# Filler products moved in front of the last token products, and two weight tiles and x's own rows fetched outside the ring

### Which function is being tuned?

```
h = rmsnorm(x); q_a,k_a,v_a,gr_a,r_a,q_b,f_b,i_b,r_b,m_a,m_b = split(h @ w_in)
o_a = gated_linear_attention(q_a, k_a, v_a, decay(gr_a), state_gla)    # gives the new state too
o_b = gated_linear_attention(silu(q_b), 1 - f, i_b, log f, state_hgrn) # f from f_b
o_a, o_b = rmsnorm per head * silu(r_a), silu(r_b)
merged = sigmoid(m_a) * (o_a @ w_branch_a) + sigmoid(m_b) * (o_b @ w_branch_b)
x = x + merged @ w_out
x = x + square(relu(rmsnorm(x) @ w_up)) @ w_down
y = rmsnorm(x)                                 # all in float32, d_model 2048, d_ff 8192
```

### What was edited?

`FILLERS` puts M 0 to 5 first, then WA 0 to 3, then M 6 and 7, so that branch A's products stand among the blocks that come earlier and are done 24 tiles before the last token tile. In the last block (V7) all 8 fillers stand between its four token tiles, so that its fourth is number 159, not 155; no branch A tile is left behind it. Branch B is summed as three quarters and one (PB: quarters 0 to 2; then the last quarters of all four blocks), and its folds and splits are each one tile sooner. Two tiles of WO, (3, 0) and (3, 3), are fetched outside the ring: 1280 of 2048 columns of the first into `own_a`, when branch A's products are done, and the rest of it, all of the second and `x_own` into `a_parts`, when the last token tile's products are done. `x_own` was fetched by GpSimd into `k` before, behind the last keys' turn.

```diff
-LAST_TURN = "WB", 0, 2
+LAST_TURN = "WB", 0, 3
-PARTIAL = [[("WB", c, q) for q in range(2)] for c in range(NC)]
+PARTIAL = [("WB", c, q) for c in range(NC) for q in range(3)]
 def group(kind, n, q):
-    return ("PB" if kind == "WB" and q < 2 else kind), n
-FILLERS = [("M", c) for c in range(2 * NC)] + [("WA", c) for c in range(NC)]
+    return ("PB" if kind == "WB" and q < 3 else kind), n
+FILLERS = [("M", c) for c in range(6)] + [("WA", c) for c in range(NC)] + [("M", 6), ("M", 7)]
...
         own = [(*item, q) for item in own for q in range(4)]
+        cuts = [q * len(own) // 4 for q in range(5)]
         if (kind, n) == LAST_TOKENS:
-            own, late = own[:4] + PARTIAL[0], PARTIAL[1] + PARTIAL[2] + own[4:] + PARTIAL[3]
+            cuts = [0, 2, 5, 8, 8]
         for q in range(4):
-            out += [(kind, n, q)] + own[q * len(own) // 4:(q + 1) * len(own) // 4]
-        out += late
-    out += [("WB", c, q) for c in range(NC) for q in (2, 3)]
+            out += [(kind, n, q)] + own[cuts[q]:cuts[q + 1]]
+    out += PARTIAL + [("WB", c, 3) for c in range(NC)]
...
                 if kind == "WB":
-                    self.at(quarters[1], "z", "PB", n)
-                    self.at(quarters[1] + 2, "fold", "PB", n)
+                    self.at(quarters[2], "z", "PB", n)
+                    self.at(quarters[2] + 1, "fold", "PB", n)
                 self.at(e, "z", kind, n)
-                self.at(e + 2, "fold", kind, n)
+                self.at(e + (1 if kind == "WB" else 2), "fold", kind, n)
...
-                self.at(e + 3, "hi", kind, n)
-                self.at(e + 4, "lo", kind, n)
+                self.at(e + (2 if kind == "WB" else 3), "hi", kind, n)
+                self.at(e + (3 if kind == "WB" else 4), "lo", kind, n)
...
-        EARLY = ST.at_quarter["DN", 0, 0]
+        EARLY = [ST.at_quarter["DN", 0, 0], ST.at_quarter["WO", ACC_N, 0], ST.at_quarter["WO", ACC_N, 3]]
+        BRANCH_A_DONE = ST.at_quarter["WA", NC - 1, 3] + 1
+        TOKENS_DONE = ST.at_quarter[(*LAST_TOKENS, 3)] + 1
-        early = [st[:, 0, 1, :], st[:, 1, 1, :], g_left[:, 0:CW], g_left[:, CW:2 * CW]]
+        early_pieces = [
+            list(zip((st[:, 0, 1, :], st[:, 1, 1, :], g_left[:, 0:CW], g_left[:, CW:2 * CW]), PIECES)),
+            [(after_branch_a[:], slice(0, own_size)), (after_tokens[:, QW:2 * QW - own_size], slice(own_size, QW))],
+            [(after_tokens[:, 0:QW], slice(0, QW))]]
...
+            def fetch_early(no, *pieces):
+                for m in pieces:
+                    to, cols = early_pieces[no][m]
+                    sp.dma_start(to, weights[EARLY[no], :, cols]).then_inc(early_in[no], 16)
...
-                    for m, cols in enumerate(PIECES):
-                        sp.dma_start(early[m], weights[EARLY, :, cols]).then_inc(early_in, 16)
-                if i == EARLY:
+                    fetch_early(0, *range(4))
+                if i == BRANCH_A_DONE + RAW_N:
+                    sp.wait_ge(mm_done, BRANCH_A_DONE)
+                    fetch_early(1, 0)
+                if i == TOKENS_DONE + RAW_N:
+                    sp.wait_ge(mm_done, TOKENS_DONE)
+                    sp.dma_start(x_own, x_own_in).then_inc(x_own_there, 16)
+                    fetch_early(2, 0)
+                    fetch_early(1, 1)
+                if i in EARLY:
                     continue
...
-                elif stage == ("fold", "WB", 0):
-                    was_filled(pool, "W", last_turn_k(BATCHES - 1))
-                    pool.dma_start(x_own, x_own_in).then_inc(x_own_there, 16)
```

More of the change, by code:

```diff
@@ L104, in stream @@
             own = own[::-1]
-        late = []
         own = [(*item, q) for item in own for q in range(4)]
+        cuts = [q * len(own) // 4 for q in range(5)]
         if (kind, n) == LAST_TOKENS:
-            own, late = own[:4] + PARTIAL[0], PARTIAL[1] + PARTIAL[2] + own[4:] + PARTIAL[3]
+            cuts = [0, 2, 5, 8, 8]
         for q in range(4):
-            out += [(kind, n, q)] + own[q * len(own) // 4:(q + 1) * len(own) // 4]
-        out += late
-    out += [("WB", c, q) for c in range(NC) for q in (2, 3)]
+            out += [(kind, n, q)] + own[cuts[q]:cuts[q + 1]]
+    out += PARTIAL + [("WB", c, 3) for c in range(NC)]
     for kind, blocks in (("WO", NC), ("UP", FF // CW)):
@@ L161, in __init__ @@
         self.at_quarter = {key: i for i, key in enumerate(self.order_of)}
-        self.own_alone = self.at_quarter["WB", 0, 2]
+        self.own_alone = self.at_quarter["WB", 0, 3]
         last_tokens = self.at_quarter[(*LAST_TOKENS, 3)]
@@ L347, in gated_merge_step @@
         w_hi = sb("w_hi", [P, PART_N, QW], F32R)
+        a_at = nc.sbuf_base + -nc.sbuf_base % 32
         a_parts = sb("a_parts", [P, 2, KT * T], F32R)
@@ L352, in gated_merge_step @@
         hid = a_parts[:, :, :].rearrange("p a n -> p (a n)")[:, 0:FT * 2 * OWN].rearrange("p (k t) -> p k t", t=2 * OWN)
+        own_size = KT * 2 * OWN
+        after_tokens = nc.alloc_sbuf_tensor_at("after_tokens", [P, 2 * KT * T], F32, offset=a_at)
+        x_own_at = FT * 2 * OWN
+        x_own = after_tokens[:, x_own_at:x_own_at + KT * OWN].rearrange("p (k t) -> p k t", t=OWN)
+        own_at = nc.sbuf_base + -nc.sbuf_base % 32
         own_a = sb("own_a", [P, KT, 2 * OWN], F32R)
+        after_branch_a = nc.alloc_sbuf_tensor_at("after_branch_a", [P, own_size], F32, offset=own_at)
         own_b = sb("own_b", [P, KT, 2 * OWN], F32R)
@@ L380, in gated_merge_step @@
         k = sb("k", [P, 4, T])
-        x_own = k[:, :, :].rearrange("p a b -> p (a b)")[:, 0:KT * OWN].rearrange("p (a b) -> p a b", b=OWN)
         v_tok = sb("v_tok", [P, 3, CW])
@@ L441, in gated_merge_step @@
         last_in = [sem(f"last_in{n}") for n in range(4 * IN_PIECES)]
-        last_hi, last_lo, early_in = sem("last_hi"), sem("last_lo"), sem("early_in")
+        last_hi, last_lo = sem("last_hi"), sem("last_lo")
+        early_in = [sem(f"early_in{n}") for n in range(3)]
         acc_free = [sem(f"acc_free{n}") for n in range(ACC_N)]
@@ L533, in raw_there @@
         def raw_there(eng, i):
-            fetched = sum(n >= FIRST and n != EARLY for n in range(i % RAW_N, i + 1, RAW_N))
+            fetched = sum(n >= FIRST and n not in EARLY for n in range(i % RAW_N, i + 1, RAW_N))
             eng.wait_ge(raw_in[i % RAW_N], 16 * fetched)
@@ L713, in quarter @@
                 no, use = ST.bank[(kind, n, q) if kind in "KV" else group(kind, n, q)]
-                first = q == 0 or (kind == "WB" and q == 2)
-                bank, last = acc[no], q == (FT if kind == "DN" else KT) // 4 - 1 or (kind == "WB" and q == 1)
+                first = q == 0 or (kind == "WB" and q == 3)
+                bank, last = acc[no], q == (FT if kind == "DN" else KT) // 4 - 1 or (kind == "WB" and q == 2)
                 if FIRST <= i < WHOLE:
@@ L963, in split @@
                     return
[L964 to L967, removed]
+                if i in EARLY:
+                    no = EARLY.index(i)
+                    act.wait_ge(early_in[no], 16 * len(early_pieces[no]))
+                    for there, cols in early_pieces[no]:
+                        ins = act.activation(w_hi[:, i % PART_N, cols], there, ACT.Copy)
                     ins.then_inc(hi_made, 1)
@@ L1224, in split @@
                 dve.wait_ge(hi_made, i + 1 - FIRST)
-                if i == EARLY:
-                    for m, cols in enumerate(PIECES):
-                        ins = dve.tensor_tensor(lo_of(i)[:, cols], early[m],
+                if i in EARLY:
+                    for there, cols in early_pieces[EARLY.index(i)]:
+                        ins = dve.tensor_tensor(lo_of(i)[:, cols], there,
                                                 w_hi[:, i % PART_N, cols].bitcast(F32), ALU.subtract)
```

### What does the profiler show before the change?

One profiled execution on the slowest core, in us unless ns is written; L12 is line 12 of the kernel. 1 busy time (PEld: TensorE's weight loads), 2 busy tenths in 40 slices (PEclk: granted clock), 3 DMA queues, 4 the chain that ended last, 5 costly groups with the idle time before them and its releaser, 6 DMA issues.

```text
span 1159.1 us, 15640 instructions; the slowest of 8 cores (1151.0 to 1159.1 us)
## 1 busy us (share of the span) xinstructions
PE 1018.9 (88%) x6234; PEld 786.9 (68%) x6234; DVE 903.1 (78%) x928; ACT 762.6 (66%) x732; POOL 121.1 (10%) x154
## 2 busy tenths in 40 slices
PE   5999999999999999999999989787776777586776
PEld 5887888888888988897888856454444444354453
DVE  5779487757698689689779899797777788777776
ACT  5796475666576666566477588677666676566664
POOL 1013101100031221212212100000000000000000
PEclk9999899999999999999999999999999999989988
DMA  9997688878799799799789799999999999999994
GB/s 261 317 314 256 196 289 300 272 268 274 269 298 335 253 287 346 252 285 326 252 267 304 263 332 343 335 341 344 338 341 342 340 336 345 340 330 342 344 327 152
DMA packets 52313, 349.26 MB, mean 301 GB/s; under 512 B 6146, under 2 KB 6547, under 8 KB 12048
## 3 DMA queue, kind: packets, MB, share of 16 engines
q1 hardware_dynamic: 49248, 338.24, 87.9%
q0 software_dynamic: 2992, 10.01, 2.5%
HBM read 341.61 MB, written 6.62 MB: 300 GB/s over the span
## 4 chain that ended last, share of the span: by engine, by line
PE 49%; DMA 24%; DVE 12%; ACT 6%; issue 5%; POOL 2%; SPq 1%; DVEq 0%; ACTq 0%
DMA raw<-weights 24%; PE acc L753 9%; PE acc L754 9%; DVE w_lo L1231 8%; PE acc L730 7%; PE acc L731 7%; PE acc L732 7%; ACT w_hi L971 5%; PE scored L705 3%; PE outs L705 3%; PE sums L705 2%; POOL tots L636 1%; POOL k L627 1%; PE folded L705 0%; SPq L549 0%
## 5 line engine op out<-in xcount | busy, mean ns | idle before, releaser
L1231 DVE TENSOR_TENSOR w_lo<-raw,w_hi 128x2048 fp32r<-128x2048 f32 x314 | 721.1, 2303 | 197.9 <-ACT w_hi L971 195.5
L971 ACT ACTIVATE w_hi<-raw 128x2048 fp32r<-128x2048 f32 x314 | 597.1, 1909 | 141.6 <-DMA raw<-weights 118.5
L730 PE MATMUL acc<-a_parts,w_hi 128*128 128x264 f32 x880 | 256.0, 291 | 4.4 <-DVE w_lo L1231 4.4
L731 PE MATMUL acc<-a_parts,w_hi 128*128 128x264 f32 x880 | 250.6, 285 | 0.0
L732 PE MATMUL acc<-a_parts,w_lo 128*128 128x264 f32 x880 | 250.3, 284 | 0.0
L753 PE MATMUL acc<-w_hi,own_h 128*80 128x512 f32 x416 | 170.3, 409 | 9.1 <-DVE w_lo L1231 6.5
L753 PE MATMUL acc<-w_hi,own_a 128*80 128x512 f32 x320 | 130.2, 407 | 50.4 <-DVE w_lo L1231 48.1
L730 PEld LDWEIGHTS acc<-a_parts,w_hi 128*128 128x128 f32 x880 | 167.0, 190 | 9.7 <-DVE w_lo L1231 7.8
L731 PEld LDWEIGHTS acc<-a_parts,w_hi 128*128 128x128 f32 x880 | 167.1, 190 | 1.5 <-issue 1.0
L732 PEld LDWEIGHTS acc<-a_parts,w_lo 128*128 128x128 f32 x880 | 166.2, 189 | 0.0
L754 PE MATMUL acc<-w_lo,own_h 128*80 128x512 f32 x416 | 164.2, 395 | 0.0
(11 more groups left out here) (231 smaller groups left out, 986.1 us busy)
## 6 DMA issues: line engine op xcount, KB each, us to landing
raw<-weights SPq DMA_DIRECT2D x314, 1024.0 KB, 11.6
raw<-weights SPq DMA_DIRECT2D x12, 256.0 KB, 12.6
work<-x_t SPq DMA_DIRECT2D x4, 528.0 KB, 9.5
raw<-weights SPq DMA_DIRECT2D x4, 512.0 KB, 12.2
st<-state_gla POOLq DMA_DIRECT2D x4, 512.0 KB, 11.0
gla_prompt<-ps POOLq DMA_DIRECT2D x8, 256.0 KB, 5.9
gla_sample<-st POOLq DMA_DIRECT2D x4, 512.0 KB, 9.8
st<-state_hgrn POOLq DMA_DIRECT2D x4, 256.0 KB, 7.3
```

The lines of the kernel that those rows point to most:

```text
L730: pe.matmul(sums, hi[:, cols], a_hi[:, kt, :], start=kt == 0, stop=False)
L731: pe.matmul(sums, hi[:, cols], a_lo[:, kt, :], start=False, stop=False)
L971: act.activation(w_hi[:, i % PART_N, :], raw_of(i), ACT.Copy).then_inc(hi_made, 1)
L1231: dve.tensor_tensor(lo_of(i), raw_of(i), w_hi[:, i % PART_N, :].bitcast(F32), ALU.subtract).then_inc(lo_made, 1)
```

### What were the times without the change?

| | |
|---|---|
| median of 3 runs | 1161.7 us (1160.78 to 1162.73) |
| the profiled execution, its own time | 1160.88 us |
| span of its slowest core (5), which the page shows | 1159.1 us (others from 1151.0) |
| TensorE busy | 1018.9 us (88%) |
| VectorE, ScalarE, GpSimd busy | 903.1, 762.6, 121.1 us |
| moved by DMA | 349.26 MB, mean 301 GB/s |
| granted TensorE clock, cores | 0.982 to 0.988 |

### What was expected?

TensorE was taken as the bound up to the last token tile, weight transfers behind it. Gains of 4.2 and 1.9 us, together 6.1, were counted as 5.5, giving 1156.2 us, between 1151.5 and 1161.5.

### Did it help?

Run time went up by 0.7%.

The change made the kernel slower: 1170.2 us (median of the five fast runs of 6) against 1162.1 us (6 runs), a ratio of 1.007 with a 95% interval of 1.0058 to 1.0081, about 8 us. The profiled execution took 1170.74 us; its slowest core (now core 1) spans 1168.9 us, and the granted clock of the cores is 0.972 to 0.978.

The account below looks back on a forecast made before the run.

Parts of the forecast that it names:

- TensorE bounds up to the last token tile, the transfers behind it: Where the change acts: TensorE busy throughout 640 to 660 us, last token product ending about 653; weight transfers never rest from about 670.
- TensorE reaches the last token tile 4 x 2.04 = 8.2 us later: Last block: four more fillers ahead of the last token tile, each costing TensorE 2.04 us of busy time, delay it 8.2 us.
- The transfers get four tiles further, 12.4 us, a gain of 4.2: At the last token tile: transfers four tiles further, 12.4 us, gaining 4.2 us; DMA idle of 6.2 us between 640 and 670.
- 1.9 us by the 0.63 tile in branch A's dead buffer, the rest saves nothing: Early WO fetch: 0.63 tile fills 1.9 us of the same DMA idle time; the rest and x's rows save no bytes.
- Branch A's products in earlier blocks trade like for like: Blocks before the last: moving branch A there trades like for like on TensorE; no size in us given.
- The way to a slower time that was named: Eight folds before the output projection: TensorE waits for ScalarE's copy; half not hidden and ring filling, about 1166 us.

### Why was the prediction wrong?

Forecast were 1156.2 us, 5.5 us faster than before; measured were 1170.2 us against 1162.1, about 8 us slower.

The main cause: in the last block the change puts three filler tiles (8 matmuls and 2 us each, where a token tile takes 6 us) in a row, twice. VectorE's program has the split of a tile three ahead, which writes its lower part, in front of its copies of the scores, which TensorE needs for its next products. With three short tiles in a row VectorE came to the first of these copies after three splits without a rest, 6.7 us, and to the last behind a split that itself waited 1.5 us for ScalarE. TensorE stood for 2.0 and 1.5 us, and after each pause ran at the lower clock for a while. With VectorE's copies put ahead of its splits in that block, and nothing else changed, the kernel took 1160.2 us, 0.6 above the kernel before in the same session, where the change as made is 8.1 above; with the same fillers spread evenly it took 1157.8, 2.4 below.

- "TensorE bounds up to the last token tile, the transfers behind it": right for the first part. From 640 to 690 us the DMA share fell from 0.87 to 0.72, 2.8 MB or 8 us. Behind it the transfers no longer bound all of the time: from 740 to 750 us the share is 0.70, where it was 0.99.
- "TensorE reaches the last token tile 4 x 2.04 = 8.2 us later", four fillers at their busy time: this is the step that failed. It came 19.3 us later (652.5 to 671.8). A filler does take 2.0 to 2.1 us at full clock. But about 4.3 us of small products (scores 1.1 us twice, outputs 1.7, a fold 0.4) came to stand ahead of it too, and the pauses and the slower clock took 7: the trace has 0.6 + 2.0 + 1.5 us of waits, and 1.5 + 0.3 us more for two token tiles and 1.3 us more for a filler at the lower clock. With VectorE's order changed alone it came at 664.6, 7.2 sooner. The cost of a tile was its busy time between 730 and 740 us, where TensorE has single tiles to do and waits 1.0 and 1.5 us between them for VectorE's lower parts; in the block VectorE's 2.2 us for a split and 1.2 us for the copies of a head's scores are together more than the filler's own time, and TensorE waits for both.
- "The transfers get four tiles further, 12.4 us, a gain of 4.2": not borne out. Without the pauses the last token tile still comes 12.1 us later, so by the prediction's own sum 12.4 - 12.1 = 0.3 us would be left: the small products alone take up the gain. The times agree: with VectorE's copies first, where the four fillers stay ahead without the two pauses, the kernel is 0.6 us above the kernel before; with the four fillers behind the last token tile it is 3.2 below, and with two ahead, spread evenly, 2.4 below (medians; by its interval none of the three is clear of no change). With all four ahead the last heads also come later: TensorE waits 3.5 us for them, a wait that is not there with the fillers behind, and the DMA share from 730 to 760 us is 0.88 (1.00 with the fillers behind). What holds the queue there was not taken apart.
- "1.9 us by the 0.63 tile in branch A's dead buffer, the rest saves nothing": not shown. With the two WO tiles back in the ring, the kernel that has the four fillers behind the last token tile took 1158.6 us instead of 1157.0, the right way but within the spread of its runs. In the change as made, with these tiles outside the ring, ScalarE waited 7.0 us for a transfer, with TensorE's `z` behind that wait; with the tiles back in the ring it waited 1.1 us, and the time was 1.7 us better (across two sessions, not clear of noise).
- "Branch A's products in earlier blocks trade like for like": nothing in the traces speaks against it; V7's first token tile starts at 617.6 us before and at 618.1 after. It was not tried alone.
- The way to a slower time that was named, folds one tile behind the sum waiting for ScalarE's copy, gave 1166 us and is seen (6.2 us once), but isn't the cause: with all of these folds kept and the four fillers moved behind the last token tile, TensorE still waits 5.3 us for `z` between 610 and 760 us, and the time is 1157.0; with VectorE's copies first it still waits 5.5 us for one, at 1160.2.

### What carries over to other kernels?

A filler is cheap only where the engines that prepare it are ahead; before moving short tiles together, follow one through every engine's program order, and look at what stands in front of the copy that the next product needs. When short tiles must stand in a row, let in-order engines serve what the bottleneck waits for now before what it needs three tiles later. A cost per tile taken from busy time, in a stretch where the engine does nothing else, is a lower bound: the waits and the small products that come along belong to it.

### What did the runs show of the hardware?

A pause of TensorE of 2.0 us, with small products either side, was followed by some 3 us at the lower clock in the kernel after (0.72 of full speed between 644 and 648 us); with the two WO tiles back in the ring the same pause, 1.96 us, was followed by a token tile at full speed (6.05 us), and in the kernel before with its fillers crowded one of 2.7 us by a token tile of 7.45 us. So the clock after a short pause is not the same from run to run.

GpSimd's four 128x224 products of the decayed keys took 4.4 us in the kernel before and with the four fillers behind the last token tile, 6.0 with the fillers even, 8.2 in the kernel after and 11.1 with VectorE's copies first, where four of VectorE's splits without a rest stood beside them. VectorE's splits overlap them by 2.4, 4.0, 6.2 and 9.0 us in these traces; what is left is 2.0 to 2.1 us in every one of the eight traces, as if GpSimd got no further while a split ran. The Trainium skill ("GPSIMD Engine Reference", section "Specifications") says that GpSimd's way to SBUF is shared with VectorE, with contention when VectorE reads two inputs there, as the splits do; these spans agree with that, but no run isolated it.
